# Moving the arena of a fused transformer kernel to a multiple of 8 KB in SBUF

**Profiler page.** The page is one execution under the profiler, slowest core; times in us unless marked ns, Lnnn a source line. Parts: engine busy times, 40 slices in busy tenths (PEclk is TensorE's granted clock), DMA queues, the critical chain, the costliest instruction groups (busy, mean ns, idle before and its releaser), DMA issues.

```text
span 2045.5 us, 23547 instructions
## 1 busy us (share of the span) xinstructions
PE 1910.1 (93%) x9301; PEld 1573.5 (77%) x9301; DVE 1516.1 (74%) x1663; ACT 1240.4 (61%) x1467; POOL 42.7 (2%) x62
## 2 busy tenths in 40 slices
PE   3889899989999999899699999999999999999997
PEld 2676799868778888677578888888878887888775
DVE  6774788556555554566589898898989888898984
ACT  3353456446644443555377777777777777777764
POOL 1000000000000000000120000000000000000100
PEclk8999899999999999899799999999999999999998
DMA  9664675575255555343399999999999999999982
GB/s 354 207 247 144 213 232 174 196 192 188 103 166 184 187 184 185 103 144 130 107 348 370 389 369 374 381 356 389 378 367 377 374 381 352 386 381 376 370 331 105
DMA packets 198711, 551.94 MB, mean 270 GB/s; under 512 B 8722, under 2 KB 44562, under 8 KB 198464
## 3 DMA queue, kind: packets, MB, share of 16 engines
q1 hardware_dynamic: 193568, 532.58, 71.4%
q0 software_dynamic: 4352, 16.52, 2.5%
q10 hardware_dynamic: 672, 1.25, 0.2%
HBM read 542.43 MB, written 12.08 MB: 271 GB/s over the span
## 4 chain that ended last, share of the span: by engine, by line
PE 66%; DVE 16%; DMA 9%; ACT 6%; issue 3%; SPq 0%; ACTq 0%; DVEq 0%
PE main L520 59%; DVE wlo L1679 9%; DMA raw<-in_moe_w 7%; ACT whi L1316 2%; PE X L520 2%; PE Y L520 2%; DMA raw<-in_w_in 1%; DVE work L1702 1%; PE Y L1025 1%; DMA raw<-in_ada_w 1%; DVE al L1670 1%; ACT xn L1347 1%; DVE gl L2138 0%; PE X L1025 0%; DMA raw<-in_w_out 0%
## 5 line engine op out<-in xcount | busy, mean ns | idle before, releaser
L1679 DVE TENSOR_TENSOR wlo<-raw,whi 128x1024 fp32r<-128x1024 f32 x946 | 1110.6, 1223 | 265.6 <-ACT whi L1316 262.1
L1316 ACT ACTIVATE whi<-raw 128x1024 fp32r<-128x1024 f32 x946 | 946.9, 1053 | 496.0 <-PE main L520 284.1
L520 PE MATMUL main<-whi,al 128*128 128x512 f32 x1504 | 599.6, 399 | 37.9 <-DVE wlo L1679 12.8
L520 PE MATMUL main<-wlo,ah 128*128 128x512 f32 x1504 | 591.3, 393 | 0.0
L520 PE MATMUL main<-whi,ah 128*128 128x512 f32 x1504 | 591.2, 393 | 0.0
L520 PEld LDWEIGHTS main<-whi,al 128*128 128x128 f32 x1504 | 286.1, 190 | 110.5 <-issue 35.7
L520 PEld LDWEIGHTS main<-whi,ah 128*128 128x128 f32 x1504 | 285.7, 190 | 60.8
L520 PEld LDWEIGHTS main<-wlo,ah 128*128 128x128 f32 x1504 | 286.4, 190 | 57.2
L520 PE MATMUL main<-whi,gl 128*128 128x512 f32 x560 | 222.6, 397 | 0.7 <-DVE wlo L1679 0.7
L520 PE MATMUL main<-whi,gh 128*128 128x512 f32 x560 | 221.0, 395 | 0.0
L520 PE MATMUL main<-wlo,gh 128*128 128x512 f32 x560 | 221.0, 395 | 0.0
(11 more groups left out here) (268 smaller groups left out, 1259.2 us busy)
## 6 DMA issues: line engine op xcount, KB each, us to landing
raw<-in_moe_w SPq DMA_DIRECT2D x338, 1024.0 KB, 7.2
raw<-in_dense_w SPq DMA_DIRECT2D x42, 1024.0 KB, 5.0
raw<-in_w_in SPq DMA_DIRECT2D x40, 1024.0 KB, 5.3
raw<-in_ada_w SPq DMA_DIRECT2D x24, 1024.0 KB, 7.2
raw<-in_w_up SPq DMA_DIRECT2D x22, 1024.0 KB, 5.3
raw<-in_w_down SPq DMA_DIRECT2D x11, 1024.0 KB, 4.9
raw<-in_w_o SPq DMA_DIRECT2D x8, 1024.0 KB, 5.1
raw<-in_ple_gate_w SPq DMA_DIRECT2D x8, 1024.0 KB, 5.1
```

The lines of the kernel that those rows point to most:

```text
L520: ins = nc.tensor.matmul(out, lhsT, rhs, start=start, stop=stop)
L1316: fn(whi[:, s, half], raw[:, r, half], ACT.Copy).then_inc(sem, 1)
L1679: last = V.tensor_tensor(wlo[:, s, half], raw[:, r, half], whi[:, s, half].bitcast(F32), ALU.subtract)
```

**Starting point.**

| | before |
|---|---|
| median of 3 runs | 2049.52 us |
| lowest, highest | 2047.31, 2050.6 us |
| profiled execution: its own time | 2047.3 us |
| profiled execution: span in the trace | 2045.5 us |
| granted TensorE clock, mean | 0.974 |
| PE, PEld busy | 1910.1, 1573.5 us |
| DVE, ACT busy | 1516.1, 1240.4 us |
| HBM read | 542.43 MB |
| DMA busy, tenths in slices 21 to 38 of 40 | 9 (90% or more) |

**Task.**

```python
def swiglu(x, w1, w3, w2):
    return (jax.nn.silu(x @ w1) * (x @ w3)) @ w2

for i in range(DEPTH_2):
    a = rmsnorm(h, mix_norm_g[i])
    proj = a @ w_in[i]
    ...
    h = h + mixed @ w_o[i]
    f = rmsnorm(h, ffn_norm_g[i])
    if i % 2 == 0:
        h = h + swiglu(f, dense_w1[j], dense_w3[j], dense_w2[j])
    else:
        h = h + moe_swiglu(f, router_w[j], moe_w1[j], moe_w3[j], moe_w2[j])
    gate = jax.nn.sigmoid(rmsnorm(h, ple_norm_g[i]) @ ple_gate_w[i])
    h = h + gate * (p[i] @ ple_proj_w[i])
```

**Patch.** The allocations of consts, vec and pinT move from before the arena to behind it. The token buffers and the weight buffers before them sum to 114,688 bytes in each partition, which is 14 x 8,192; consts, vec and pinT are 10,352, 1,536 and 4,096 bytes. The arena's start was 130,688 (rounded up to 32) and becomes 114,688, if the first tile lies at a multiple of 8 KB. gh and gl start with the arena and 28,672 bytes behind it.

```diff
         ah, al = sb("ah", [P, KD, S], F32R), sb("al", [P, KD, S], F32R)
-        consts = sb("consts", [P, C_END])
-        vec = sb("vec", [P, NVT * P])
-        pinT = sb("pinT", [P, 2, DPLE // P, S])
 
         work_at = -(-nc.sbuf_base // 32) * 32
         work = sb("work", [P, ARENA])
         gh = nc.alloc_sbuf_tensor_at("gh", [P, KF, S], F32R, offset=work_at)
         gl = nc.alloc_sbuf_tensor_at("gl", [P, KF, S], F32R, offset=work_at + 4 * KF * S)
+        consts = sb("consts", [P, C_END])
+        vec = sb("vec", [P, NVT * P])
+        pinT = sb("pinT", [P, 2, DPLE // P, S])
         stat = sb("stat", [P, 256])
```

**Forecast.** The prediction took TensorE's matmuls (59% of the chain of waits) and the halves' subtraction L1679 (another 9%) to bound the kernel. Its sum was 2049.5 - 0.3, about 2049 us, range 2044 to 2054.

**After the run.** New time over old: 0.9969, so close to no change.

The changed kernel takes 2042.32 us (median of 10 runs, 2037.82 to 2047.71) against 2049.24 us for the kernel before (10 runs, 2047.31 to 2052.68; the 2049.52 us above is the median of the first three). The ratio is 0.9969, with a 95% interval of 0.9959 to 0.9978: about 7 us faster. The profiled execution took 2044.27 us, with a span of 2042.5 us. The instructions and their order are the same on every engine.

What follows compares the result with a forecast made beforehand.

Steps and rivals of the forecast that it cites:

- Nothing is added to or taken from any engine's work: Whole kernel: engines' lists of work unchanged, so time changes only if durations depend on operands' place; same time, chance 0.77.
- ScalarE and VectorE work at the same pace wherever the arena lies: Expert stage, kernel before: ScalarE writes gh in 1021 ns, ah 1008; VectorE at 512 columns 693 against 692 ns.
- The 0.3 us that the prediction took off for ScalarE's writes of gh: Whole kernel: 24 writes of gh at 13 ns each, 0.3 us if all were on the chain of waits.
- A matmul with gh as its stationary operand has a mean span 5 ns longer than one with ah: Expert stage: spans 395 against 390 ns; if true spacing, 10 us saved, 2040 us; faster had chance 0.13.
- The DMA engines are busy nine tenths or more in the expert stage: Expert stage: DMA load by the page's slices, given as a reason to hold the faster case, 2040 us, unlikely.
- Slower, if aligned operands collide: Aligned arena falls into step with aligned buffers, so accesses collide; 8 us more, 2057 us; slower had chance 0.10.
- VectorE's work in the arena: VectorE's chain outside L1679, about 8% of the span, 150 us; an assumed twentieth more would be 8 us.
- The starting addresses: Arena taken to move from byte 130,688 of a partition to 114,688; ah and al taken to begin at multiples of 8 KB.

**Why the prediction was wrong.**

The main cause of the measured 7 us: in the kernel before, the distance between the stationary operand of TensorE's products (gh and gl, the two parts of the hidden layer, which lie in the arena of temporaries) and the moving one (whi and wlo, the two halves of the weights) was an odd multiple of 128 bytes, and each of 1,944 such products took about 5.4 ns longer (231.0 against 225.6 ns from one weight load to the next in the expert stage, 6.5 ns in the dense part's down projection). The change made the distance a multiple of 256 bytes. With the changed kernel's arena pushed up by 128 bytes the kernel took 2049.52 us (ratio 1.0006) and the products 230.7 ns; with 256 or 512 bytes instead it kept its gain (2042.98 and 2040.41 us).

- Nothing is added to or taken from any engine's work: right, and so was the conclusion that only a duration that depends on an operand's place could change the time.
- ScalarE and VectorE work at the same pace wherever the arena lies: right. ScalarE writes gh in 1021 ns before and 1023 ns after, VectorE gl in 693 and 693 ns. The 0.3 us that the prediction took off for ScalarE's writes of gh was no gain: it came from gh's 1021 ns against ah's 1008 ns, and after the change the two still differ, at 1023 and 1006 ns.
- A matmul with gh as its stationary operand has a mean span 5 ns longer than one with ah, but, as the prediction put it, "spans are not spacing, so I hold it unlikely" that this is a cost: this is the step that failed, and so the sum put the term at nothing. Spans are indeed not spacing, but the spacing stood in the weight loads of the same trace: busy plus idle over count, 224.9 ns with ah and 231.0 with gh. The difference was a true one. The prediction had priced it, at about 1,950 products times 5 ns, 10 us and 2040 us, and then gave it a chance of 0.13. The kernel took 2042.32 us, and the products with gh became 5.4 ns shorter.
- The DMA engines are busy nine tenths or more in the expert stage, which speaks against a gain there: borne out for that stage as far as single executions show it, but the prediction let it stand for the whole kernel. In a stretch that holds nearly all of the expert stage, 1,240 products became shorter by an estimated 6.7 us together, and the stretch itself was about 2 us shorter (867 against 869 us, four single executions with the short spacing and two with the long one). The other 700 products lie outside it, for one part in the dense down projection, where the page shows the DMA engines busy for five tenths and the chain of waits is TensorE's products without a break: that piece became 2.05 us shorter. Where the rest of the expert stage's saving went is not shown. In 750 us of it ScalarE waited 35 us less for buffers and 32 us more for weights after the change, but with the arena another 256 bytes higher and the same gain, it waited for both as in the kernel before (94.5 and 79.7 us, against 90.0 and 88.9).
- Slower, if aligned operands collide: the opposite was found. When only whi and wlo were moved by 128 bytes, so that the two operands of every product with 512 moving columns of weights lay an odd multiple of 128 bytes apart, the kernel took 2063.1 us, 1.0065 of the kernel before, and the products with ah (the activations' high part in the other stages) rose from 225 to 230.7 ns too. VectorE's work in the arena, which the prediction had priced at 8 us more, did not slow down (693 ns before and after).
- The starting addresses were taken as if the first buffer lay at a multiple of 8 KB; it lies at 16,512. So, other than the prediction says, ah and al do not begin at multiples of 8 KB. The distances, which are what counts, were right. The old order of the buffers with the arena 384 bytes higher, 131,072 bytes behind the first buffer, gave the full gain (2041.11 us), so neither the reordering nor the lower place took part. Nor did the multiple of 8 KB: with the changed kernel's arena 512 bytes higher the kernel took 2040.41 us.

The Trainium skill, SBUF — State Buffer, section "Who interferes with whom", gives TensorE two read ports, one for the matmul's moving operand and one for its weight load, and calls them independent. The runs do not bear that out in full: with the same instructions, the pace of load and product depends by 5.4 ns on the distance between these two operands.

What happens inside the chip at an odd multiple of 128 bytes was not measured. Distances that are not multiples of 128 were not tried. Which operand is delayed, the moving or the stationary one, cannot be read from these traces either. The cost is shown for 512 moving columns only: in the first feed-forward part the weight halves are the stationary operand and 256 columns of activations the moving one, and by the starts of the loads these products stayed at 120 ns (119 with whi and wlo moved by 128 bytes).

**What to carry to other kernels.**

Where TensorE sets the pace, take the spacing of its products for each pair of operands as busy plus idle of the weight loads over their count. Take it where the loads wait for nothing else, since a wait for another engine counts as idle too. Two pairs of the same shape that differ by some ns in every product are a real cost, and thousands of products make it worth a few bytes of padding. In this kernel the distances between the stationary and the moving buffer that were a multiple of 256 bytes were fast, and the odd multiples of 128 slow; print the addresses instead of adding up sizes, since the first buffer need not start at 0. When an argument says that placement can't matter, compare groups by spacing and not by mean span before calling the alternative unlikely. And when another engine's load speaks against a gain in one stage, ask how much of the work lies outside that stage.

**What the hardware did that was not expected.**

The pace of products with 512 moving columns changed from 225.6 to 231.0 ns with 128 bytes of distance, at a granted clock of 1.00 throughout the expert stage. The excess is there all along: with the starts of the loads compared one by one between the kernel before and the changed one, and long waits capped, it is 6.5 ns on average in the dense part's down projection and 5.3 ns from 1100 us on, and no run of 96 products has a mean under 4.6 ns.

Moving every buffer up by 128 bytes, which keeps all distances and puts raw at 16,640 (a multiple of 256) instead of 16,512, gave another 9 us: 2032.94 us. The windows view of the expert stage (length, busy times, granted clock, DMA share, GB/s) shows the changed kernel at

```profile
1100.00:1850.00 750.00, 745.01 (x3376) 611.43 (x3376) 669.51 (x600) 573.81 (x611) 3.29 (x6) 1.00 1.00 375
```

and the one with everything moved at

```profile
1100.00:1850.00 750.00, 747.21 (x3395) 616.01 (x3394) 675.09 (x605) 578.11 (x614) 3.28 (x6) 1.00 1.00 378
```

The weights came at 378 instead of 375 GB/s. The stretch from the 321st to the 921st rounding took 861.2 us, against 865.4 to 869.5 us in all the kernels but the one with the halves moved. In the trace's records of DMA packets from 1100 to 1900 us, 63,802 of 67,648 packets of 4 KB (94%) took exactly 159 ns with everything moved, and 53,613 of 67,221 (80%) in the changed kernel; most of the others there took 160 to 170 ns. In the six other kernels, which also have raw at 16,512, the share is 81 to 82%. So how long a packet takes goes with the place of the buffers, and raw is the one that the weights are written to. But the mean over all these packets is 171.5 ns against 171.7 ns, so the packets' own time does not account for the 9 us. No run moved raw alone, so the cause stays open.
